# Sample-state updates of an mLSTM cell: one fp32r pass over 96 stacked rows in place of two bf16 passes

## What was changed

Keys and values are split into two fp32r parts instead of three bf16 parts: the rounded upper part, and the rest. Three blocks of 32 partitions hold upper x upper, upper key x lower value and lower key x upper value, so one matmul of 96 contraction rows takes the place of two of 128. `kS`, `vS` and `kM` become fp32r tiles of 96 partitions; the mask copy handles 512 elements on 96 partitions, where it handled 1024 on 128; a split is three instructions, where it was ten.

```diff
@@ -564,8 +564,8 @@
 NCS = 3
 
 
-K_BLOCKS = [[(0, 0), (0, 3), (1, 1)], [(1, 0), (0, 1), (1, 3)], [(0, 2), (1, 2)]]
-V_BLOCKS = [[(0, 0), (0, 1), (0, 2)], [(1, 0), (0, 3), (1, 2)], [(1, 1), (1, 3)]]
+K_HI, K_LO = (0, 1), 2
+V_HI, V_LO = (0, 2), 1
 
 
 def stage_cell(nc, k, ctx):
@@ -588,10 +588,9 @@
     pS = sb("pS", [S, S])
 
 
-    kS = sb("kS", [128, 2, AD], BF16)
-    vS = sb("vS", [128, 2, AD], BF16)
-    kM = sb("kM", [128, 2, 2, AD], BF16)
-    left = sb("left", [S, AD])
+    kS = sb("kS", [3 * S, AD], F32R)
+    vS = sb("vS", [3 * S, AD], F32R)
+    kM = sb("kM", [3 * S, 2, AD], F32R)
     cst = sb("cst", [128, 2, AD])
     nP = sb("nP", [128, AH * HF])
     stat = sb("stat", [128, NT, 6])
@@ -635,9 +634,7 @@
             pe.wait_ge(k.km_ready, u + 1)
             for ft in range(HF):
                 b, full = open_bank(pe, k, ("up", h, s, ft))
-                for c in range(2):
-                    m = pe.matmul(b[:, :], kM[:, s % 2, c, 128 * ft:128 * ft + 128], vS[:, c, :], start=c == 0, stop=c == 1)
-                m.then_inc(full, 1)
+                pe.matmul(b[:, :], kM[:, s % 2, 128 * ft:128 * ft + 128], vS[:, :], start=True, stop=True).then_inc(full, 1)
 
     def turn_samples(pe, h):
         pe.wait_ge(k.hn_ready, (NT + 1) * (h + 1))
@@ -646,17 +643,12 @@
             m = pe.transpose(b[:, S * ft:S * ft + S], hn_of(h)[0:S, 0, 128 * ft:128 * ft + 128], k.ident[0:S, 0:S])
         m.then_inc(full, 1)
 
-    def split(eng, st, src, dst, rest, blocks):
-
-        for part in range(3):
-            (c, b0), *more = blocks[part]
-            first = dst[32 * b0:32 * b0 + 32, c, :]
-            st.then(eng.tensor_copy(first, src))
-            for c2, b2 in more:
-                st.then(eng.tensor_copy(dst[32 * b2:32 * b2 + 32, c2, :], first))
-            if part < 2:
-                st.then(eng.tensor_tensor(rest, src, first, ALU.subtract))
-                src = rest
+    def split(eng, st, src, dst, upper, low):
+
+        first, second = (dst[S * b:S * b + S, :] for b in upper)
+        st.then(eng.tensor_copy(first, src))
+        eng.tensor_copy(second, first)
+        st.then(eng.tensor_tensor(dst[S * low:S * low + S, :], src, first, ALU.subtract))
 
     @block.tensor
     def _(pe):
@@ -791,7 +783,7 @@
             if h:
                 bank, n = k.bank_of[("up", h - 1, SB - 1, HF - 1)]
                 pool.wait_ge(k.bank_full[bank], n)
-            split(pool, ps, vt[0:S, NT, :], vS, left[:, :], V_BLOCKS)
+            split(pool, ps, vt[0:S, NT, :], vS, V_HI, V_LO)
             pool.sem_inc(k.vs_ready, 1)
             pool.wait_ge(k.qw_ready, h + 1)
             for ft in range(HF):
@@ -829,7 +821,7 @@
             if u >= 2:
                 bank, n = k.bank_of[("up", (u - 2) // SB, (u - 2) % SB, HF - 1)]
                 act.wait_ge(k.bank_full[bank], n)
-            act.activation(kM[:, s % 2, :, :], kS[:, :, :], ACT.Copy, scale=k.tmask[:, s:s + 1]).then_inc(k.km_ready, 1)
+            act.activation(kM[:, s % 2, :], kS[:, :], ACT.Copy, scale=k.tmask[0:3 * S, s:s + 1]).then_inc(k.km_ready, 1)
 
         def sample_deviation(h):
             act.wait_ge(k.var_ready, 2 * h + 2)
@@ -935,7 +927,7 @@
             drained(dve, k, ("ktok", h, NT))
             if h:
                 dve.wait_ge(k.km_ready, SB * h)
-            split(dve, st, kw[0:S, NT, :], kS, num4[0:S, :], K_BLOCKS)
+            split(dve, st, kw[0:S, NT, :], kS, K_HI, K_LO)
             dve.wait_ge(k.dve_step, k.steps["dve"])
             dve.sem_inc(k.ks_ready, 1)
             if h:
```

## The computation

```python
def _mlstm_chunk(carry, inp):
    c_st, n_st, m_st = carry
    q, k, v, ig, lf = inp
    ...
    num = jnp.einsum('bhts,bhse->bhte', s, v) + w_inter[..., None] * jnp.einsum('bhtd,bhde->bhte', q, c_st)
    ...
    w_row = jnp.exp(b[..., -1:] - b + ig - m_new[..., None])
    decay = jnp.exp(b[..., -1] + m_st - m_new)
    c_new = decay[..., None, None] * c_st + jnp.einsum('bhs,bhsd,bhse->bhde', w_row, k, v)
```

## Where the time went without the edit

| | before |
|---|---|
| median of 3 runs | 1621.39 us (1615.42 to 1625.13) |
| profiled execution, its own time | 1623.15 us |
| span of the profile | 1621.3 us |
| mean granted TensorE clock | 0.923 |
| busy TensorE matmul, weight load | 1430.4 us (88%), 1083.3 us (67%) |
| busy VectorE, ScalarE, GpSimd | 743.4 us (46%), 542.3 us (33%), 363.9 us (22%) |
| `kM` x `vS` matmuls (L639) | 67.1 us in 240 records, mean 422 ns |
| VectorE update of the sample states (L895) | 88.4 us in 128 instructions, 57.4 us idle before them for L639 |

### Its profile

The page is one execution under the profiler, slowest core; times in us unless marked ns, Lnnn a source line. Parts: engine busy times, 40 slices in busy tenths (PEclk is TensorE's granted clock), DMA queues, the critical chain, the costliest instruction groups (busy, mean ns, idle before and its releaser), DMA issues. The chain is left out here.

```text
span 1621.3 us, 23239 instructions
## 1 busy us (share of the span) xinstructions
PE 1430.4 (88%) x8970; PEld 1083.3 (67%) x8986; DVE 743.4 (46%) x1362; ACT 542.3 (33%) x1123; POOL 363.9 (22%) x431
## 2 busy tenths in 40 slices
PE   6998949999999986999949889989999869889885
PEld 5887545464645536987737689989999735455454
DVE  1534142745638275324475544431112356556645
ACT  4111032141412314224364434332332225555433
POOL 5000024150422310000000132120000027677710
PEclk9999879998989997999969989999999959999988
DMA  6110023636447364231238433111233313223011
GB/s 175 53 52 0 1 83 130 222 131 245 156 178 263 130 225 168 103 114 60 104 135 288 138 126 105 53 57 54 103 105 93 64 40 96 73 82 105 28 68 56
DMA packets 92660, 180.80 MB, mean 112 GB/s; under 512 B 7255, under 2 KB 37235, under 8 KB 92371
## 3 DMA queue, kind: packets, MB, share of 16 engines
q1 hardware_dynamic: 80598, 129.04, 24.2%
q0 software_dynamic: 11952, 50.27, 8.6%
HBM read 133.45 MB, written 54.17 MB: 116 GB/s over the span
## 5 line engine op out<-in xcount | busy, mean ns | idle before, releaser
L1755 PE MATMUL ps<-axh,awh 128*128 128x288 f32 (+1 forms) x512 | 151.1, 295 | 7.7 <-DVE awl L1845 5.5
L2418 POOL TENSOR_SCALAR P<-P,rc 128x128 f32<-128x128 f32 (+3 forms) x128 | 136.4, 1082 | 74.6 <-DVE rc L2352 74.5
L1756 PE MATMUL ps<-axl,awh 128*128 128x288 f32 (+1 forms) x512 | 149.9, 293 | 0.0
L1757 PE MATMUL ps<-axh,awl 128*128 128x288 f32 (+1 forms) x512 | 149.0, 291 | 0.0
L348 PE MATMUL ps<-xnT,wring 128*128 128x288 f32 (+1 forms) x512 | 120.5, 397 | 1.1 <-PEq L2673 1.1
L895 DVE SCALAR_TENSOR_TENSOR wring<-wring,nbw,ps 128x512 f32<-128x512 f32 x128 | 88.4, 744 | 59.7 <-PE ps L639 57.4
L348 PEld LDWEIGHTS ps<-xnT,wring 128*128 128x128 f32 x512 | 97.9, 192 | 20.9 <-ACT xnT L269 1.2
L1845 DVE TENSOR_TENSOR awl<-wring,awh 128x1024 fp32r<-128x1024 f32 x32 | 39.3, 1229 | 156.6 <-ACT awh L1809 156.6
L1755 PEld LDWEIGHTS ps<-axh,awh 128*128 128x128 f32 x512 | 98.6, 193 | 8.0 <-DVE awl L1845 5.7
L2304 ACT ACTIVATE P<-ps,nmx 128x128 f32<-128x128 f32 (+3 forms) x128 | 66.0, 528 | 106.2 <-DVE nmx L2341 106.2
L1757 PEld LDWEIGHTS ps<-axh,awl 128*128 128x128 f32 x512 | 99.1, 194 | 0.0
(11 more groups left out here) (485 smaller groups left out, 3181.5 us busy)
## 6 DMA issues: line engine op xcount, KB each, us to landing
wring<-in_state_C_dram SPq DMA_DIRECT2D x32, 1024.0 KB, 5.9
out_dram<-wring POOLq DMA_DIRECT2D x32, 1024.0 KB, 5.2
wring<-in_a_w_up_dram SPq DMA_DIRECT2D x8, 2048.0 KB, 8.6
wring<-in_b_w_in_dram SPq DMA_DIRECT2D x8, 2048.0 KB, 7.8
wring<-in_a_w_down_dram SPq DMA_DIRECT2D x4, 2048.0 KB, 7.9
out_dram<-in_cache_win_dram POOLq DMA_DIRECT2D x8, 1016.0 KB, 15.6
wring<-in_w_kv_dram SPq DMA_DIRECT2D x3, 2048.0 KB, 7.8
arena<-in_cache_kv_dram SPq DMA_DIRECT2D x40, 128.0 KB, 2.8
```

The costliest lines, as they stand in the source:

```text
L1755: pe.matmul(out, w_hi, x_hi, start=kt == 0, stop=False)
L1756: pe.matmul(out, w_hi, x_lo, start=False, stop=False)
L1757: m = pe.matmul(out, w_lo, x_hi, start=False, stop=kt == KD - 1)
L2418: m = pool.tensor_scalar(p, p, rc[:, t % 2, gpar, a:a + 1], None, ALU.mult)
```

## Measured

The edit hardly moved the run time (-0.34%).

| | before | after |
|---|---|---|
| median of 20 runs | 1619.99 us (1615.42 to 1625.13) | 1614.13 us (1608.65 to 1623.07) |
| standard deviation of the runs | 2.0 us | 4.3 us |
| span of the profile | 1621.3 us | 1611.6 us |
| mean granted TensorE clock | 0.923 | 0.917 |
| busy PE, PEld | 1430.4, 1083.3 us | 1421.4, 1092.1 us |

The ratio is 0.9966 with a 95% interval of 0.9951 to 0.9981: 5.9 us faster, where 16 to 17 were forecast. The runs also spread twice as far as before.

A forecast was written before the change was run, and what follows sets the result against it. TensorE was taken to bound the cell until each head's last numerator product, then VectorE's pace for samples 5 to 7. Saving 5.2 us a head less 1 us for the clock gave 4 x 4.2 = 17 us: 1604 us, range 1594 to 1615.

The forecast's parts named there:

- the term for the clock: Low clock behind one-column products and behind the tail of each head: 1 us a head given back for both.
- a low stretch keeps its length: Behind one-column products: at unchanged length in time, sample 4 or the numerators slide in, losing half of 2.8 us.
- 5.2 us a head: Saving on the path before deduction: samples 0, 1 and 4 0.79 us each, samples 2 and 3 about 1.4 us each.
- 0.79 us was forecast for a sample at full clock: Sample-state products: four fp32r matmuls take 0.95 us where eight bf16 ones took 1.74 us; samples 0, 1 and 4.
- The 1.9 us forecast for four at the low clock: Sample-state products: a sample's four fp32r matmuls take 1.9 us at half clock, where eight bf16 ones took 3.28 us.
- A head was called 85 us long: The cell, 260 to 600 us, was taken as four heads of about 85 us.
- Samples 5 to 7 gain nothing: Behind a head's last numerator product: no saving, as VectorE's 2.72 us a sample is already longer than 1.74 us.
- The shorter splits and masks gain nothing: Splits on VectorE and GpSimd, masks on ScalarE: off the path; only sample 5's mask had TensorE waiting.
- The prediction's strongest way to a slower kernel: Low clock through every head's key, value and numerator products: some 8 us each against 5.2 saved, 1633 us; slower 0.04.

## Afterwards

### Why the prediction was wrong

**What the time is made of.** The change saves TensorE 3.5 us a head at the full clock, and TensorE's clock takes more than half of it back. With the clock held at full speed (the one-column sums widened in both kernels) the stretch of a head from the first prompt-state product to the numerators took 35.8 us without the change and 32.3 us with it: 14.1 us in all. In the kernels as they are, with one-column sums, the same stretch went from 40.1 us to 38.0 us on average, 8.4 us in all, since its time at the low clock grew from 10.2 us to 13.7 us a head. In the projections and scores between the heads another 3.2 us went the same way: in all they ran 6.8 us at the low clock before and 13.7 us after. 14.1 - 5.7 - 3.2 = 5.2 us, and the cell in the trace is 5.1 us shorter. What the low clock costs per microsecond did not change: (40.06 - 35.79) / 10.24 = 0.42 without the change and (37.97 - 32.27) / 13.65 = 0.42 with it. Its length did.

**Why the clock stays low longer.** The one-column sums (the prompt normaliser and the denominators) keep TensorE busy with weight loads, and the clock falls to 0.50 in them; with the sums widened to 120 columns it stayed at 1.00 up to the numerators in every head. Denser work follows, the products of sample 2. In head 1 before the change the clock was back as its eight matmuls ended, ahead of the denominators, which then took 2.29 us. After the change the sample's four matmuls ran for 1.9 us at the low clock, the clock was not back behind them, the denominators took 4.26 us, and the low clock lasted 17.1 us. That the missing matmul time does this is shown by the old kernel with one of its two bf16 matmuls left out: it had low stretches of 13.7 to 17.1 us and took 1612.2 us, like the changed kernel's 1614.1 us. A shift of the moment at which the clock falls does not explain it: in the two heads where that moment can be compared, it fell 2.94 us into the sums in the old kernel and 2.98 us into them with the one matmul left out, and the low clock lasted 10.2 and 17.1 us. The Trainium skill, "TensorE: Matmul & The Clock Gate", section "What's actually happening", says that "the default state is throttled, and activity releases the throttle". The trace agrees in that the clock depends on what TensorE runs, but being busy is not enough: the granted clock was 0.51 from 367.0 to 384.4 us, with TensorE busy in all 17.40 us.

**The step that failed.** It is the term for the clock. The prediction knew of this cost and took 1 us a head for it, on the assumption that a low stretch keeps its length when work is taken out of it. The time at the low clock grew instead, to 17.1 us in two of four heads. It then covers work that the forecast had at full clock: the denominators of head 1 took 4.26 us in place of 2.29. The cost was 8.9 us in the cell (5.7 + 3.2), measured from a saving of 3.5 us a head at full clock. Counted as the prediction counted, 5.2 us a head less the 1.3 us that the cell gained, it was 3.9 us where 1 was taken. Head 0 alone reached the 5.2 us that the forecast had before its deduction: its stretch fell from 39.82 to 34.64 us. But its time at the low clock shrank there, from 10.2 to 6.8 us, so this is no support for a length that stays. Heads 1 and 3, with 17.1 us, gained 0.6 and 0.5 us.

**Sizes.** 0.79 us was forecast for a sample at full clock; 1.74 - 1.03 = 0.71 us was measured, as the four fp32r matmuls take 1.03 us and not 0.95. The 1.9 us forecast for four at the low clock stand against 1.88 and 2.01 us measured. These sizes were nearly right and touch the time little: five samples at 0.71 us make the 3.5 us a head that the change is worth at the full clock. A head was called 85 us long; the first prompt-state products of heads 0 and 1 are 94.8 us apart, which touches no term.

**What held.** Samples 5 to 7 gain nothing, as VectorE sets their pace: from the first numerator to the samples' denominators a head took 25.17 us before and 25.18 after. The shorter splits and masks gain nothing that can be seen. The prediction's strongest way to a slower kernel, the low clock held through every product of every head, did not come about, but it was the right direction.

**The spread.** The runs of the changed kernel spread with a standard deviation of 4.3 us against 2.0 before; with the sums widened, four runs of each kernel lay within 1600.6 to 1605.1 us and 1590.0 to 1595.0 us. The spread goes with the clock: the four slowest of the changed kernel's twenty runs (1619.5 to 1623.1 us) had a mean granted clock of 0.910 to 0.912, all others 0.914 to 0.924. That fits a cell whose low stretches fall differently from run to run, 6.8 to 17.1 us a head within one trace, though only one run of it has a trace. The same section of the Trainium skill calls the number of slow matmuls at the start of a kernel "run-variable"; no run here looks at a start by itself.

**What stays open.** The profiled executions differ by 9.7 us, the medians by 5.9. Of the 9.7, 4.2 us lie behind the first product of the gate stage, in code that is the same. There the profiled run of before spent 149 us at the low clock and that of after 142 us, which goes the right way; why is open, and the medians don't show it. How the average loss divides between stretches is known from one trace of each kernel alone. The moment at which the clock falls within the sums was never moved by itself, so its own share is not measured.

### What to carry to other kernels

Before counting a saving on TensorE, look at the granted clock next to it: work taken out of a stretch with light one-column products can also be the work that brought the clock back. Price the saving once with the clock held up, in two kernels that are otherwise equal, and look at how long each low stretch lasts, not only at its price per matmul. Here the cheaper gain stood beside the change: making the light products wider, for 0.1 us more in a group of eight, gave 18 us without the change.

### What the runs showed of the hardware

- A matmul against one column of ones costs nearly as much as one against 120 columns. This is the timeline of the kernel before with 120 columns of ones (L717, eight records of 128 x 120):

```profile
366.82 1.15 PE L717 MATMUL ps<-ones_wide,kw 128*128 128x120 f32 x8
...
368.22 1.15 PE L717 MATMUL ps<-ones_wide,kw 128*128 128x120 f32 x8
```

  A group follows the last after 1.40 us, and the granted clock stays at 1.00. With one column, in the old kernel with one bf16 matmul left out, it was 1.29 us while the clock was up:

```profile
368.85 1.05 PE L713 MATMUL ps<-ones,kw 128*128 128x1 f32 x8
...
370.14 1.05 PE L713 MATMUL ps<-ones,kw 128*128 128x1 f32 x8
```

- TensorE can be busy in all of 17.40 us and still have the low clock: 0.51 in head 1 of the changed kernel, where the stretch begins in one-column matmuls.
- With every product issued twice, 96 contraction rows took 1638.3 us and 128 rows 1627.8 us, with up to 23.9 us at the low clock before a head's numerators against 13.7. The timeline with 96 rows shows that the matmuls themselves run at the bf16 pace at the low clock, 0.43 us for 512 columns:

```profile
380.44 0.63 PE L638 MATMUL ps<-vS,kM 96*128 96x512 f32 x1
380.86 0.63 PE L637 MATMUL ps<-vS,kM 96*128 96x512 f32 x1
```

  At the full clock they follow each other after 0.23 to 0.24 us.
